# A two-layer attention encoder on one core: the value products of P's low part with 64 weight columns in place of 128

## What was changed

`values` now takes only the first `rows` columns of the `vv` block as weights, and writes only as many rows of `ps_o`: 128 for P's high part, `HD` = 64 for P's low part. The product of P's low part with V's low part is left out. In the last key block of each group the two matmuls change places, so that the group still ends with a matmul that writes all 128 rows. The number of matmuls and what they stream stay as they were, and so do the waits.

```diff
                 for j in range(nk // P):
-                    for s in range(2):
-                        mm = pe.matmul(blocks(ps_o[:, 0:256]), vv[:, k0 // P + j, g // 4 % 2, :],
+                    for s in ((0, 1), (1, 0))[j == nk // P - 1]:
+                        rows = (P, HD)[s]
+                        mm = pe.matmul(blocks(ps_o[0:rows, 0:256]), vv[:, k0 // P + j, g // 4 % 2, 0:rows],
                                        PT[:, s, j, units, :], start=n == 0, stop=n == 2 * nk // P - 1)
                         n += 1
                 mm.then_inc(S["pv"], 1)
```

## The program it belongs to

```
p = jax.nn.softmax(s, axis=-1)
return jnp.einsum('bhqk,bkhd->bqhd', p.astype(v.dtype), v)
```

## Baseline

| what | before |
|---|---|
| median of three runs | 2806.12 us (2805.36 to 2809.89) |
| the profiled execution's own time | 2809.95 us |
| its span, first to last instruction | 2808.1 us |
| mean granted clock of PE, as a share of 2.4 GHz | 0.988 |
| PE busy | 2699.4 us, 96% |
| PEld busy | 2245.7 us, 80% |
| DVE busy | 1757.6 us, 63% |
| POOL busy | 1435.2 us, 51% |
| ACT busy | 943.5 us, 34% |

### Its profile

One profiled execution on the slowest core, in us unless ns is written; L12 is line 12 of the kernel. 1 busy time (PEld: TensorE's weight loads), 2 busy tenths in 40 slices (PEclk: granted clock), 3 DMA queues, 4 the chain that ended last, 5 costly groups with the idle time before them and its releaser, 6 DMA issues. The chain is left out here.

```text
span 2808.1 us, 41204 instructions
## 1 busy us (share of the span) xinstructions
PE 2699.4 (96%) x13500; PEld 2245.7 (80%) x13500; DVE 1757.6 (63%) x2843; ACT 943.5 (34%) x1746; POOL 1435.2 (51%) x1353
## 2 busy tenths in 40 slices
PE   6999999989999999999998999999999999999996
PEld 4888888878788887887767888888887788878875
DVE  5666666664855555555577777777566545555555
ACT  3555544562411000011235666666532001111002
POOL 2333344465656555656643333333766555665554
PEclk8999999999999999999999999999999999999998
DMA  5433334334312111111235333334432111111112
GB/s 163 109 95 91 85 77 106 90 123 138 90 46 60 52 45 49 52 56 45 69 96 138 97 88 99 92 87 142 136 98 61 49 49 60 45 57 55 45 45 75
DMA packets 273210, 228.43 MB, mean 81 GB/s; under 512 B 44585, under 2 KB 237473, under 8 KB 272897
## 3 DMA queue, kind: packets, MB, share of 16 engines
q1 hardware_dynamic: 271223, 222.16, 28.4%
q10 hardware_dynamic: 1859, 4.64, 0.5%
HBM read 158.06 MB, written 17.04 MB: 62 GB/s over the span
## 5 line engine op out<-in xcount | busy, mean ns | idle before, releaser
L773 POOL TENSOR_SCALAR xT<-xT,rden 128x1024 f32<-128x1024 f32 (+2 forms) x256 | 278.0, 1086 | 645.7 <-DVE rden L1898 645.7
L814 POOL TENSOR_TENSOR ring<-block_t,ring 128x512 fp32r<-128x512 f32 x312 | 411.0, 1317 | 24.9
L1176 PE MATMUL psS<-times_r,ring 128*128 128x512 f32 x928 | 366.6, 395 | 16.0 <-ACT rstd L1589 9.5
L812 POOL CAST ring<-block_t 128x512 fp32r<-128x512 f32 x312 | 208.8, 669 | 322.1 <-PE psD L1210 138.3
L1483 ACT ACTIVATE pt<-psD 128x512 fp32r<-128x512 f32 (+2 forms) x512 | 257.9, 557 | 337.5 <-PE psD L985 336.5
L1177 PE MATMUL psS<-times_r,ring 128*128 128x512 f32 x928 | 363.3, 391 | 0.0
L1178 PE MATMUL psS<-times_r,ring 128*128 128x512 f32 x928 | 363.1, 391 | 0.0
L1906 DVE TENSOR_TENSOR pt<-psD,pt 128x512 fp32r<-128x512 f32 (+2 forms) x512 | 303.8, 635 | 81.3 <-ACT pt L1483 80.7
L2097 DVE TENSOR_TENSOR xT<-psD,xT 128x512 f32<-128x512 f32 x320 | 218.8, 690 | 175.1 <-PE psD L1210 175.1
L1890 DVE CUSTOM_DVE_ANT_0 xT<-psS,xT 128x1024 f32<-128x1024 f32 (+2 forms) x256 | 287.5, 1123 | 4.3 <-PE psS L972 3.4
L1472 ACT ACTIVATE xT<-xT,mneg 128x1024 f32<-128x1024 f32 (+2 forms) x256 | 273.5, 1069 | 35.6 <-DVE mneg L1890 35.3
(11 more groups left out here) (288 smaller groups left out, 5005.2 us busy)
## 6 DMA issues: line engine op xcount, KB each, us to landing
block_t<-in_w_gate SPq DMA_DIRECT2D x96, 256.0 KB, 2.9
block_t<-in_w_up SPq DMA_DIRECT2D x96, 256.0 KB, 3.3
block_t<-in_w_down SPq DMA_DIRECT2D x88, 256.0 KB, 3.1
kq<-split_x SPq DMA_DIRECT2D x126, 128.0 KB, 2.4
kq<-row SPq DMA_DIRECT2D x126, 128.0 KB, 2.3
xT<-rel_c SPq DMA_DIRECT2D x16, 960.0 KB, 5.3
stage<-in_w_even SPq DMA_DIRECT2D x24, 512.0 KB, 3.8
heads<-o_out SPq DMA_DIRECT2D x128, 64.0 KB, 2.1
```

What stands on the lines that cost most here:

```text
L773: pool.tensor_scalar(s, s, rden[:, t % 4:t % 4 + 1], 1.0, ALU.mult, ALU.mult).then_inc(S["normed"], 1)
L814: pool.tensor_tensor(lo, src, hi.bitcast(F32), ALU.subtract).then_inc(S["ws"], 1)
L1176: pe.matmul(o, unit(u, 0)[:, w], hi, start=first and k == 0, stop=False)
```

## Expected

PE was taken to bound the kernel, its value products paced by the stream, not the weight loads. The terms summed 0 + 0 + 0 = 0 us, so 2806.1 us by median, range 2799 to 2811 us.

## On the chip

Change in run time: -0.2%.

| | before | changed |
|---|---|---|
| median of 14 runs each | 2806.56 us (2805.18 to 2809.94) | 2801.39 us (2797.35 to 2808.11) |
| ratio of the changed to before | | 0.998, 95% interval 0.9972 to 0.9989 |
| the profiled execution | 2809.95 us | 2803.93 us |

The change makes the kernel 5 us faster, 0.2%, and the interval excludes no change. The forecast was 2806.1 us, by a sum of zero. The time lies in the range given, 2799 to 2811 us, and just outside the likeliest case's own, 2802 to 2811 us.

What follows compares the result with a forecast made beforehand.

Steps and rivals of the forecast that it cites:

- the likeliest case: No change in the kernel's time, by the zero sum, D or +4 us: chance 0.72, own range 2802 to 2811 us.
- What bounds the kernel: Attention: PE is busy nearly throughout, 96% of the span, so a ns taken from PE is mostly a kernel ns.
- The pace and what sets it: Value matmuls: 120.0 ns is 256 columns at one a cycle plus 13.3 ns, so the load doesn't set it.
- rival A: Value products: the 13.3 ns beside the stream belong to the load; 928 fall to 108 ns, -11 us, chance 0.13.
- The floor: A 128-column load alone takes 108 ns, read from the transposes, 12 ns below the value products' 120 ns.
- The term of narrower loads: 928 value loads shorten by 53 to 57 ns, hidden beside 120 ns streams: 0 us, ends -11 and -22 us.
- Changes of width: 1600 switches between 128 and 64 weight columns in the value groups cost 0 us, ends +4.0 and +8 us.
- rival C: Value groups: a drain at each of 1600 width changes, 163 ns each, +261 us, 3067 us, chance 0.03.
- The order of the last pair, the result's rows, the other engines: Swapping each group's last two matmuls, writing fewer `ps_o` rows, and the other engines' unchanged instructions: 0 us each.
- Rival B: Value products: narrow loads break the even pace, all 1856 pay 4.3 ns, +8 us, 2814 us, chance 0.12.
- D: The chip loads all 128 columns whatever the width: 0 us, counted within the no-change chance of 0.72.
- The signs to look for: Value loads of 192 and 135 ns, sixteen matmuls in 1.92 us; distance 114 ns says A, 123 B, 200 C.

Runs made afterwards that it cites:

- feed-forward run: Kernel before, feed-forward gate and up products: the weights' low-part product moved second of three and cut to 64 weight columns; 2810.64 us, order-only control 2809.09 us.
- the first run: Changed kernel with all value products back at 128 weight columns, keeping only the last pair's new order; 2806.89 us against 2806.96 us before, ratio 1.0001.

## Afterwards

### Why the prediction was right or wrong, point by point

*What bounds the kernel.* Right: PE's distances in attention became time nearly one to one, 4.8 of 5.2 us here and 10.4 of 12.5 us with the mostly narrow products.

*The pace and what sets it.* This is the step that failed. The forecast took the two distances, 226.7 and 120.0 ns, found their difference to be one column a cycle, and wrote that the load can't set the 120 ns unless the agreement is chance. The agreement did not bear that out. Among narrow products 256 columns take 113.8 ns, 7 ns beside the stream at 2.4 GHz, and 128 columns 60 ns, again 7. At 512 columns it is 13 ns, and a narrower load did not lessen it (229.8 ns against 226.9). So the 13 ns at 512 columns have a cause that is not the load's width, and no run here shows which; of the 13 ns at 256 columns about 6 go away with the narrow products. That the two sums were equal looks like chance, and that is as much as can be said. A line through two points can't tell a constant from a third cause that sits in one of them. The trace of before held a test: the first distance of a group is 113.6 ns where the later ones are 120. There was also a hint in the rows: value loads of 192 ns where others took 188. The forecast quoted it for rival A and gave it no weight in the sum. By itself it prices nothing, since the wide loads beside 128 streamed columns show 192 ns as well, at 112 ns a product.

*The floor.* Wrong in its grounds, near in its number: the transposes' 108 ns aren't a load's, a wide load asks for 112 ns. What bounds the gain from below is the stream: 113.8 ns where narrow products stand in a row.

*The term of narrower loads.* Put at 0 with ends of -11 and -22 us; measured -4.8 us, by the distances. The row chosen as nearest, 32-column weights beside 512 columns, was the wrong one to go by: there the stream, 213 ns, is far longer than a wide load's 112, and narrowing the load freed nothing in the feed-forward run either.

*Changes of width.* Right as to drains. The two kinds in turn (2801.39 us) and in runs (2800.07 us) can't be told apart, and a change of width passes at 117 ns where rival C wanted 283. The Trainium skill's "TensorEngine Tiling (Array Packing)", section "Key Properties", has the engine drain when the tiling mode changes. If a 64-column matmul of this type changed the mode, 1600 drains would show; they don't, with 32, 64, 96 or 112 columns. The +4 us for the narrow ones did not come: under 256 columns the mean fell to 116.8 ns.

*The order of the last pair, the result's rows, the other engines.* For the order 0, as the first run shows, and for the other engines 0, by the page's busy times. That the rows not written are worth nothing is not shown by itself, because no run changes them without the load.

*Rival A* was the nearest: the width stands behind part of the 120 ns, and that part goes with the narrow products. It had the price at -11 us and asked for 6 ns or more a narrow product; by the distances the narrow products bring 4.8 us / 928 = 5.2 ns. Its mechanism was half right, since the 13 ns beside 512 columns did not go with the load's width. *Rival B* has a real effect behind it, +3 ns a matmul in the feed-forward run, in another place than this change touches. *Rival C* did not happen, and *D* is out by the 135 ns.

*The signs to look for.* The two load forms and PEld's busy time came as written, but for the wide loads, which fell to 189 ns where 192 were named. Sixteen matmuls span 1.87 us, not 1.92. Of the distances none of the three marks was met: 116.8 ns lies between 114 (A) and 120 (no change), a gap that the list should not have had, since it is where a half-effect falls.

By the bound of 0.2% the result counts as no change, with a ratio of 0.998 that sits on it. The interval says the gain is real, so the forecast's zero was wrong by one term, the narrower loads. That the time lies in the range is owed to its lower end, which went half the way into rival A; the sum and the likeliest case's own range missed it.

### What to carry to other kernels

Where the time of a weight load comes within a few ns of the time of the stream beside it, as 112 and 114 ns do here, treat both as suspects: a load hidden on paper may still slow the stream. In this kernel an eighth off the load in every second product freed it. Before costing such an edit at nothing, look for rows with the same stream and a shorter load, or for a product whose weights were loaded early; a fit through two points with different streams is no test. And by the load's width the saving was a step here, so that trimming further bought nothing, while narrowing more of the products did.

### What the runs showed of the hardware that I had not expected

- For this operand type a wide load by itself allows a matmul every 112 ns, and 256 streamed columns one every 113.8 ns; both together take 120 ns in a row. The first product of such a row still takes 113.6 ns. 240 columns with the same load take 112 ns, and in alternation with wide loads ones of 112 columns bring the mean from 119.4 to 117.0 ns.
- Beside the stream at 2.4 GHz 128 and 256 columns leave 7 ns among narrow products, 512 columns 13 ns with wide ones.
- Beside 512 columns, narrow loads among wide ones raise the mean distance from 226.9 to 229.8 ns, the wide neighbours' too.
- The transposes' distance is 109 ns (median) with loads of 128 and of 64 columns alike.
